# The three sigmoid steps of the gate tiles, done for two tiles side by side

**Profiler page.** The page is one execution under the profiler, slowest core; times in us unless marked ns, Lnnn a source line. Parts: engine busy times, 40 slices in busy tenths (PEclk is TensorE's granted clock), DMA queues, the critical chain, the costliest instruction groups (busy, mean ns, idle before and its releaser), DMA issues.

```text
span 2605.0 us, 38072 instructions; the slowest of 8 cores (2594.6 to 2605.0 us)
## 1 busy us (share of the span) xinstructions
PE 2526.3 (97%) x13456; PEld 1256.7 (48%) x13456; DVE 1461.3 (56%) x1732; ACT 780.8 (30%) x1533; POOL 306.3 (12%) x288
## 2 busy tenths in 40 slices
PE   6999999999999999999998999999999999999997
PEld 3545666344444444444443677344444444444443
DVE  3544453576564554554579444575565465465478
ACT  2324554333303303303303555433311401401400
POOL 2100000000130120220220000000022022021020
PEclk9999999999999999999999999999999999999998
DMA  9785445744455456366389644742755455456463
GB/s 143 109 127 81 78 83 126 143 120 91 88 113 115 80 117 116 76 122 116 70 151 190 128 82 81 157 140 52 146 97 130 82 97 130 84 95 129 90 121 129
DMA packets 85893, 288.10 MB, mean 111 GB/s; under 512 B 34384, under 2 KB 53456, under 8 KB 54352
## 3 DMA queue, kind: packets, MB, share of 16 engines
q0 software_dynamic: 46464, 211.34, 47.2%
q1 hardware_dynamic: 39248, 74.34, 9.3%
HBM read 467.08 MB, written 23.07 MB: 188 GB/s over the span
## 4 chain that ended last, share of the span: by engine, by line
PE 88%; DVE 4%; issue 3%; ACT 3%; DMA 2%; DVEq 0%; POOL 0%; ACTq 0%; POOLq 0%; SPq 0%
PE psum L426 28%; PE psum L764 27%; PE psum L683 27%; PE psum L491 2%; ACT spare L822 2%; DVE racc L1080 1%; DMA wring<-w_kv 1%; DMA rexu<-w_gate 1%; DVE rext L1077 1%; PE psum L659 1%; DMA xreg<-rexu 1%; PE psum L619 1%; ACT rext L822 0%; DVE racc L1077 0%; PE psum L447 0%
## 5 line engine op out<-in xcount | busy, mean ns | idle before, releaser
L426 PE MATMUL psum<-xreg,wring 128*128 128x512 bf16 x1792 | 405.3, 384 | 9.9 <-DMA wring<-w_kv 5.6
L426 PE MATMUL psum<-wring,xreg 128*128 128x256 bf16 (+1 forms) x2592 | 350.4, 294 | 1.9 <-DVE rexu L1080 1.9
L1077 DVE TENSOR_TENSOR racc<-racc,psum 128x1024 f32<-128x1024 f32 (+1 forms) x210 | 235.0, 1134 | 174.7 <-PE psum L764 167.5
L683 PE MATMUL psum<-xreg,wring 128*128 128x512 bf16 x1392 | 319.4, 379 | 0.8 <-ACT misc L822 0.8
L764 PE MATMUL psum<-wring,xreg 128*128 128x512 bf16 x1408 | 308.6, 379 | 0.0
L426 PEld LDWEIGHTS psum<-wring,xreg 128*128 128x128 bf16 x2592 | 250.3, 98 | 93.4 <-issue 15.1
L426 PEld LDWEIGHTS psum<-xreg,wring 128*128 128x128 bf16 x1792 | 174.6, 99 | 220.0 <-issue 27.1
L764 PEld LDWEIGHTS psum<-wring,xreg 128*128 128x128 bf16 x1408 | 137.8, 98 | 166.1
L683 PEld LDWEIGHTS psum<-xreg,wring 128*128 128x128 bf16 x1392 | 136.1, 98 | 165.3 <-issue 1.3
L1031 ACT COPY misc<-psum 128x512 f32<-128x512 f32 x58 | 33.9, 585 | 605.5 <-PE psum L683 605.4
L683 PE MATMUL psum<-rext,spare 128*128 128x512 bf16 x928 | 209.8, 379 | 0.7 <-DVE spare L1077 0.7
(11 more groups left out here) (154 smaller groups left out, 2877.1 us busy)
## 6 DMA issues: line engine op xcount, KB each, us to landing
wring<-w_up POOLq DMA_DIRECT2D x64, 1024.0 KB, 9.5
wring<-w_down POOLq DMA_DIRECT2D x60, 1024.0 KB, 8.4
wring<-w_gla POOLq DMA_DIRECT2D x26, 1024.0 KB, 9.3
racc<-x_own SPq DMA_DIRECT2D x16, 1024.0 KB, 14.1
y<-racc SPq DMA_DIRECT2D x15, 1024.0 KB, 15.1
rext<-r_saved SPq DMA_DIRECT2D x12, 1024.0 KB, 7.2
xreg<-xT_prev POOLq DMA_DIRECT2D x16, 512.0 KB, 24.6
xreg<-xT_own POOLq DMA_DIRECT2D x16, 512.0 KB, 18.9
```

The source lines that it names most:

```text
L426: ins = h.matmul(out, lhsT=lhs(kc), rhs=rhs(kc), start=kc == 0, stop=kc == 15)
L683: ins = h.matmul(bk[:, :], lhsT=left[:, kc * 128:(kc + 1) * 128], rhs=right[:, kc, :], start=kc == 0 and before is None, stop=kc == 7, ski ...
L1077: return h.tensor_tensor(out, in0, in1, op)
```

**Old kernel.**

- median of 3 runs: 2604.57 us (2604.18 to 2709.68)
- the profiled execution's own time: 2606.53 us
- its span on the slowest core: 2605.0 us
- spans of the 8 cores: 2594.6 to 2605.0 us
- TensorE matmul busy: 2526.3 us (97%)
- VectorE busy: 1461.3 us (56%)
- ScalarE busy: 780.8 us (30%)
- GpSimd busy: 306.3 us (12%)
- chain that ended last: TensorE 88%, VectorE 4%, issue 3%, ScalarE 3%, DMA 2%

**Task.**

```python
proj = jnp.einsum('bsd,de->bse', x, w_in[l])
q_g, k_g, v_g, g_g, gk_lo, q_s, k_s, v_s = jnp.split(proj, pts, axis=-1)
...
o = o * lax.rsqrt(jnp.mean(jnp.square(o), axis=-1, keepdims=True) + RMS_EPS)
o = o * norm_w.astype(jnp.float32) * jax.nn.silu(g_out.astype(jnp.float32))
```

**Patch.** On ScalarE and VectorE the unit `gproj` (one tile) is replaced by `sigma` (two tiles), which stands in the list behind the second `gproj` of a pair. ScalarE does the first step of both tiles, then the second of both, then the third of both; VectorE does `silu` and `gw_d` of one tile and then of the other, as before. TensorE ignores `sigma` and keeps its `gproj` units and their order. `weave` puts no unit behind a `sigma`, so the units that it put behind a `gproj` stand ahead of the `sigma` of its pair.

```diff
--- before.py
+++ after.py
@@ -36,6 +36,8 @@
     debt = [0.0] * len(lights)
     for unit in main:
         out.append(unit)
+        if unit[0] == "sigma":
+            continue
         for i, (side, rate) in enumerate(lights):
             debt[i] += rate
             while debt[i] >= 1.0:
@@ -79,7 +81,10 @@
 
 def gla_order(hd):
     o = [("kproj", hd, 0), ("kproj", hd, 1), ("qproj", hd, 0), ("qproj", hd, 1)]
-    return o + [("vproj", hd, tq) for tq in range(4)] + [("gproj", hd, tq) for tq in range(4)]
+    o += [("vproj", hd, tq) for tq in range(4)]
+    for k in range(2):
+        o += [("gproj", hd, 2 * k), ("gproj", hd, 2 * k + 1), ("sigma", hd, k)]
+    return o
 
 
 def chunk_order(hd):
@@ -935,18 +940,24 @@
                     h.wait_ge(*at("ps", "vproj", p, hd, tq))
                     done(h.copy(v_tok[hd % 2][:, tq * 2:tq * 2 + 2, :], seat["vproj", p, hd, tq][:, :].rearrange("p (t e) -> p t e", t=2)), "v_a", p, hd, tq)
 
-            def gproj(p, hd, tq):
-                tf = tmpf[2 + tq % 2]
-                if tq < 2:
-                    h.wait_ge(*at("kdT", p, hd, tq))
-                else:
-                    h.wait_ge(*at("gw_d", p, hd, tq - 2))
-                h.wait_ge(*at("ps", "gproj", p, hd, tq))
-                done(act(tf, seat["gproj", p, hd, tq][:, :], AF.Exp, scale=-1.0), "sig_e", p, hd, tq)
-                h.wait_ge(*at("sig_e", p, hd, tq))
-                done(act(tf, tf, AF.Ln, bias=1.0), "sig_l", p, hd, tq)
-                h.wait_ge(*at("sig_l", p, hd, tq))
-                done(act(tf, tf, AF.Exp, scale=-1.0), "sig", p, hd, tq)
+            def sigma(p, hd, k):
+                tiles = (2 * k, 2 * k + 1)
+                for tq in tiles:
+                    tf = tmpf[2 + tq % 2]
+                    if tq < 2:
+                        h.wait_ge(*at("kdT", p, hd, tq))
+                    else:
+                        h.wait_ge(*at("gw_d", p, hd, tq - 2))
+                    h.wait_ge(*at("ps", "gproj", p, hd, tq))
+                    done(act(tf, seat["gproj", p, hd, tq][:, :], AF.Exp, scale=-1.0), "sig_e", p, hd, tq)
+                for tq in tiles:
+                    tf = tmpf[2 + tq % 2]
+                    h.wait_ge(*at("sig_e", p, hd, tq))
+                    done(act(tf, tf, AF.Ln, bias=1.0), "sig_l", p, hd, tq)
+                for tq in tiles:
+                    tf = tmpf[2 + tq % 2]
+                    h.wait_ge(*at("sig_l", p, hd, tq))
+                    done(act(tf, tf, AF.Exp, scale=-1.0), "sig", p, hd, tq)
 
             def chunk(p, hd, t):
                 i = 3 * (t % 4)
@@ -1060,7 +1071,7 @@
             h.wait_ge(*at("sinks"))
             done(act(sinkexp[:], sinkexp[:], AF.Exp), "sinkexp")
             own = {"vband": vband, "kband": kband, "lowgate": lowgate, "decay": decay, "edge": edge, "sproj": sproj, "kproj": kproj,
-                   "qproj": qproj, "vproj": vproj, "gproj": gproj, "chunk": chunk, "score": score, "blend": blend,
+                   "qproj": qproj, "vproj": vproj, "sigma": sigma, "chunk": chunk, "score": score, "blend": blend,
                    "rescale1": rescale1, "x1turn": x1turn, "up": up, "pair": pair}
             for p in range(2):
                 for kind, *k in attention_order(p) + mlp_order(p):
@@ -1195,7 +1206,11 @@
                     h.wait_ge(*at("ps", "vproj", p, hd, tq))
                     done(h.tensor_copy(v_tok[hd % 2][:, tq * 2:tq * 2 + 2, :], seat["vproj", p, hd, tq][:, :].rearrange("p (t e) -> p t e", t=2)), "v_d", p, hd, tq)
 
-            def gproj(p, hd, tq):
+            def sigma(p, hd, k):
+                for tq in (2 * k, 2 * k + 1):
+                    silu(p, hd, tq)
+
+            def silu(p, hd, tq):
                 tf = tmpf[2 + tq % 2]
                 h.wait_ge(*at("sig", p, hd, tq))
                 done(tt(tf, tf, seat["gproj", p, hd, tq][:, :], ALU.mult), "silu", p, hd, tq)
@@ -1480,7 +1495,7 @@
                 elif kind == "state":
                     state(*k)
             own = {"kband": kband, "decay": decay, "edge": edge, "sproj": sproj, "kproj": kproj, "qproj": qproj, "vproj": vproj,
-                   "gproj": gproj, "attn": attn, "chunk": chunk, "score": score, "blend": blend, "carry": carry, "oproj": oproj,
+                   "sigma": sigma, "attn": attn, "chunk": chunk, "score": score, "blend": blend, "carry": carry, "oproj": oproj,
                    "centre1": centre1, "rescale1": rescale1, "up": up, "xsum": xsum, "wsum": wsum, "pair": pair, "down": down,
                    "aone": aone, "atwo": atwo, "athree": athree, "afour": afour, "bone": bone, "btwo": btwo, "bfour": bfour, "phase": phase, "uncarry": uncarry, "centre2": centre2, "rescale2": rescale2, "close": close}
             for p in range(2):
```

**Outcome.** The kernel now needs 1.0% more time.

The changed kernel takes 2630.84 us (median of 4 runs, 2630.43 to 2633.44) against 2604.38 us: a ratio of 1.0104 with a 95% interval of 1.0091 to 1.0116, or 26.5 us more. All eight cores are later, 2622.1 to 2631.9 us where they were 2594.6 to 2605.0 us. The instructions are as many as before (38072).

The account below looks back on a forecast made before the run. TensorE was taken to bound the kernel (97% busy, 88% of the chain). Delays at the head ends came to 8 to 9 us per pass, 17 us for two passes, giving 2621 us, range 2610 to 2634.

Parts of the forecast that it names:

- That little would be won: ScalarE's gaps between one tile's dependent steps, about 0.1 us, lie beside TensorE's matmuls; packing them removes almost nothing from the chain.
- That the next head's attention tile comes later: At head boundaries, later sigmoids lengthen TensorE's 6.3 us of waits one for one; about 2 and 0.6 us at heads 1, 2.
- up to 1 us for head 3: Head 3 feeds no boundary with a next head's masked attention tile; up to 1 us was allowed there.
- That gate tile 3 waits for the bank of tile 1: In head 0, gate tile 3's matmuls take tile 1's bank, emptied only at about 274: roughly 3 us of new stall.
- The boundary behind head 0: At the end of head 0, the second pair follows a later tile and its blend; boundary (284.69) 5 to 6 us later.
- The clock: Stalls of 3 us may lower TensorE's clock; once or twice more would add 3 to 6 us, given half a chance.
- The state copies: TensorE's two state-copy waits of 2.4 us may shrink a little, as a chunk no longer stands behind a sigmoid.
- The other side: Strongest case for not slower: the chunks' earlier state copies and slack before later waits absorb the delays; time stays 2603 us.

**Why the prediction was right in direction and low in size.**

**The main cause.** Of the eight PSUM banks that TensorE takes in turn, a gate tile's bank is freed by VectorE's `silu`, which needs the finished sigmoid. The change puts the sigmoids of a pair behind the units woven after its second tile, and at the end of head 0 such a unit is a window-attention blend, for whose matmuls and VectorE step ScalarE stands idle 7 to 8 us, time in which it made sigmoids before. The banks come free late (the `silu` of tile 0 ends 6.6 us behind the blend's first matmul, and ended 0.5 us ahead of it), and TensorE stalls three times in a pass: for the banks of gate tiles 0, 1 and 2, 1.6, 1.0 and 5.7 us in the first pass. With the pairs moved ahead of those units and nothing else changed, the kernel took 2615.6 us instead of 2630.8. With head 0 alone done as before, 2616.5. The rest is the order of the steps: with the pairs moved ahead and the steps done tile by tile, the kernel took 2599.4 us, beside 2600.9 us for the kernel before. Of the loss 19.1 us are idle time of TensorE, and most of the rest is matmuls at a lower clock.

**That little would be won.** The prediction held that packing ScalarE's steps removes almost nothing from the chain, since they lie beside matmuls. ScalarE is busy 5.1 us less, and no part of that shows in the time. Right.

**That the next head's attention tile comes later.** It said that TensorE's six waits for the masked attention tile, 6.3 us in all, would grow through the later sigmoid of a head's last tile. With head 0 left as before they grew to 11.5 us, and the kernel took 2616.5 us. With the steps done tile by tile in the changed kernel they fell from 8.4 to 2.8 us, and 7.5 us came back. Right in mechanism, and in idle time: it put the ends of heads 1 and 2 at 2 and 0.6 us a pass, 5.2 us in two passes, and from 6.3 to 11.5 us is 5.2 us. Yet the kernel with head 0 left as before was 12.5 us slower than the kernel before (9 us by its median core). Most of what is beyond the idle time is the clock, which these terms had at nothing: TensorE was busy up to 6.1 us more, and in one place a q projection behind a stall of 2.47 us took 5.30 us instead of 3.62. Of the up to 1 us for head 3 little is seen: the waits of the score matmuls behind it on VectorE went from 3.6 to 4.1 us.

**That gate tile 3 waits for the bank of tile 1.** It foresaw about 3 us. Measured: 1.59 us at the score matmul in front (bank of tile 0) and 1.02 us at gate tile 3 itself, 2.6 us. Right.

**The boundary behind head 0, the step that failed.** The first matmul with the masked attention tile of head 0, among head 1's projections, was placed 5 to 6 us later and came 11.1 us later in the first pass and 9.8 us in the second. The prediction took the delay for that of the exponentials that lead to this tile, with TensorE reaching the boundary in time. But head 1's first k projection takes the bank of gate tile 2, whose sigmoid stands behind the second of the two blends there. It waited 5.7 us, and itself, the attention matmuls and the second k projection ran one after another only then, so that the attention tile was ready before TensorE asked for it. With only the banks of the two k projections exchanged, the kernel took 2624.3 us, 6.6 us less, of which 4.0 us are idle time. Followed for tile 1, the rotation of the banks was not followed for tile 2, eight uses further on. In idle time this cost the sum little, which is partly luck: the stalls put 6.6 and 7.2 us on the boundary in the two passes, the larger part through a wait that was not counted. The remaining 4.2 us of the first pass, and 2.3 us of the second, are matmuls at a lower clock.

**The clock, the term that was too small.** The forecast gave half a chance to 3 to 6 us for matmuls at a lower clock behind stalls, and its 17 us are idle time alone. Idle time grew by 19.1 us; TensorE's busy time grew by 8.8 us with the same matmuls, and that is most of what the sum lacked. In the 28 us around the end of head 0 the granted clock of the slowest core was 0.82 where it had been 1.00; it was 0.55 while gate tile 3's matmuls took 6.46 us in the first pass. The k projection behind the long stall took 5.0 and 5.9 us in the two passes, 3.6 at full clock. The Trainium skill, "TensorE: Matmul & The Clock Gate", Part 1, names two levels, 1.2 and 2.4 GHz, the lower one for an engine that has idled. The trace agrees as far as it goes: the 6.46 us of these thirty-two matmuls are 1.8 times the 3.65 us that they took elsewhere, so most of them ran at the lower level.

**The state copies.** That TensorE's waits of 2.4 us for the copies of the running state might shrink did not happen: they are 2.4 us after, too.

**The other side.** That slack would absorb the delay and leave 2603 us did not come true; it does for what is left when only a pair's first tile waits for its second. With the pairs ahead of the woven units and the steps tile by tile, the kernel took 2599.4 us beside 2600.9 us for the kernel before.

The forecast was 2621 us with a range of 2610 to 2634; 2630.8 us lies inside, with 26.5 us of loss where 17 were forecast.

**What to carry to other kernels.**

In a kernel whose engines walk one order with banks taken in turn, moving a step on an engine that is mostly idle is not free: count, for each buffer that it empties, what takes that buffer one turn of the rotation later, and on which path the step now stands. Doing the steps of two tiles side by side ended ScalarE's work on a pair sooner (3.15 us for the six steps instead of 3.95), but not VectorE's: it got its first tile 0.6 us later and was done with both in 5.6 us, 5.5 with the steps tile by tile. Where the first tile was ready well before the second, at the ends of heads 1 and 2, TensorE waited 1.1 to 1.6 us longer for the attention tile. And a stall of a few us costs its length and then, on some cores, the clock. The Trainium skill, "Perfetto Trace Analysis", Identifying Performance Opportunities, reads a gap that repeats on the engine that should be saturated as a possible lack of SBUF or PSUM for the next tile. Here three stalls stood at the same matmuls in both passes, and each was a wait for a PSUM bank, though the eight banks had sufficed before: they were emptied later.

**What the runs showed of the hardware.**

Two short stalls can lower TensorE's clock on one core and not on another. In the same execution of the changed kernel, gate tile 3 stands behind the same stalls of 1.6 and 1.0 us on every core; in the first pass its 32 matmuls took 3.65 us on cores 0, 1 and 7, 5.0 to 5.3 us on cores 4 and 6, and 6.5 us on cores 2, 3 and 5. The granted clock was 1.00 during them on core 0 and 0.55 on core 3. In the second pass they took 3.65 us on cores 0, 3, 4 and 6 and 5.3 us on the other four, so it is no property of a core. Core 3, first pass:

```profile
273.29 6.46 PE L431 MATMUL psum<-wring,xreg 128*128 128x256 bf16 x32 [1.02 <-DVE spare L1088]
```

Core 0, first pass:

```profile
269.35 0.37 PE L624 MATMUL psum<-racc,misc 64*128 64x512 bf16 x1 [1.58 <-DVE spare L1088]
270.74 3.65 PE L431 MATMUL psum<-wring,xreg 128*128 128x256 bf16 x32 [1.02 <-DVE spare L1088]
...
281.10 6.18 PE L431 MATMUL psum<-xreg,wring 128*128 128x512 bf16 x16 [5.71 <-DVE spare L1088]
```

After the third stall, 5.7 to 6.1 us, the k projection was slow on all eight, 4.7 to 6.3 us. A core's loss from such stalls therefore differs by a few us: TensorE was busy 2529.2 to 2535.8 us on the cores whose records are complete, and 2522.8 to 2526.4 us before, while the waits for the banks and the attention tile differ by under 1 us between the cores. Of these, the two slowest cores, 3 and 5, have the most busy time, over 2535 us.
